# Hybrid decoder step: the first C job of the short convolution inside the last scan chunk, and finals of the last three row tiles behind their own sums

**Profile.** The page is one execution under the profiler, slowest core; times in us unless marked ns, Lnnn a source line. Parts: engine busy times, 40 slices in busy tenths (PEclk is TensorE's granted clock), DMA queues, the critical chain, the costliest instruction groups (busy, mean ns, idle before and its releaser), DMA issues.

```text
span 1312.8 us, 23583 instructions; the slowest of 8 cores (1306.1 to 1312.8 us)
## 1 busy us (share of the span) xinstructions
PE 1260.9 (96%) x8596; PEld 757.0 (58%) x8596; DVE 805.7 (61%) x1110; ACT 602.5 (46%) x1120; POOL 251.1 (19%) x253
## 2 busy tenths in 40 slices
PE   4899999999999999898999999999999999999996
PEld 2455556666666666555666666666666654444443
DVE  5478887557567787867377985556555458321225
ACT  5488775557554667664454344443333210000312
POOL 0100000000003536352564211211111100000020
PEclk9899999999999999988999999999999999999998
DMA  8975545334222322207457667788887649533345
GB/s 236 187 164 129 129 97 107 65 66 72 42 35 46 51 48 50 49 1 166 76 129 149 141 171 186 160 178 159 187 191 167 138 94 257 107 65 65 64 113 212
DMA packets 35991, 155.84 MB, mean 119 GB/s; under 512 B 3869, under 2 KB 9157, under 8 KB 26949
## 3 DMA queue, kind: packets, MB, share of 16 engines
q0 software_dynamic: 20816, 82.39, 38.6%
q1 hardware_dynamic: 14250, 71.56, 16.2%
q10 hardware_dynamic: 812, 0.38, 0.1%
HBM read 209.97 MB, written 27.25 MB: 181 GB/s over the span
## 4 chain that ended last, share of the span: by engine, by line
PE 92%; DVE 3%; issue 2%; ACT 2%; DMA 1%; DVEq 0%; SPq 0%; ACTq 0%
PE ps L507 66%; PE ps L1473 17%; PE ps L755 1%; PE ps L347 1%; PE ps L795 1%; PE ps L784 1%; ACT s_gi L306 1%; PE ps L845 1%; PE ps L632 1%; DMA s_gi<-xs 1%; PE ps L1448 1%; PE ps L371 1%; PE ps L655 1%; PE ps L766 1%; PE ps L780 0%
## 5 line engine op out<-in xcount | busy, mean ns | idle before, releaser
L507 PE MATMUL ps<-s_big,s_Wp 128*128 128x347 bf16 (+2 forms) x4992 | 757.0, 313 | 0.3 <-DVE s_big L1297 0.2
L507 PEld LDWEIGHTS ps<-s_big,s_Wp 128*128 128x128 bf16 x4992 | 486.1, 98 | 261.9 <-issue 2.8
L575 DVE SCALAR_TENSOR_TENSOR s_big<-s_big,s_cvec 128x1040 f32<-128x1040 f32 (+1 forms) x132 | 174.4, 1321 | 39.7 <-ACT s_big L549 30.0
L485 POOL DMA_DIRECT2D s_Wp<-w_cols x124 | 67.2, 544 | 655.6 <-PE ps L507 617.6
L507 PE MATMUL ps<-s_post,s_Wp 128*128 128x512 bf16 x640 | 145.4, 386 | 3.3 <-DVE s_post L334 2.6
L1473 PE MATMUL ps<-s_Wp,s_post 128*128 128x512 bf16 x512 | 112.2, 379 | 1.0 <-ACT s_big L1313 1.0
L1473 PE MATMUL ps<-s_Wp,s_gi 128*128 128x512 bf16 x512 | 111.9, 379 | 0.0
L507 PEld LDWEIGHTS ps<-s_post,s_Wp 128*128 128x128 bf16 x640 | 62.6, 99 | 77.7 <-issue 9.2
L1092 ACT ACTIVATE s_Sf<-s_smp_f 128x128 f32<-128x128 f32 x256 | 87.1, 391 | 25.2 <-DVE s_smp_f L1116 20.4
L1256 DVE TENSOR_TENSOR s_big<-ps,s_big 128x347 f32<-128x347 f32 (+1 forms) x48 | 24.9, 518 | 104.4 <-PE ps L507 104.4
L1473 PEld LDWEIGHTS ps<-s_Wp,s_post 128*128 128x128 bf16 x512 | 49.7, 98 | 62.4 <-issue 3.6
(11 more groups left out here) (277 smaller groups left out, 1336.4 us busy)
## 6 DMA issues: line engine op xcount, KB each, us to landing
s_Wp<-w_cols POOLq DMA_DIRECT2D x124, 512.0 KB, 6.7
s_post<-sssm SPq DMA_DIRECT2D x16, 1024.0 KB, 8.4
ssm_smp<-s_post SPq DMA_DIRECT2D x16, 1024.0 KB, 6.0
s_Wp<-w_out POOLq DMA_DIRECT2D x7, 2048.0 KB, 15.6
s_gi<-xs SPq DMA_DIRECT2D x12, 1024.0 KB, 9.6
s_big<-xs SPq DMA_DIRECT2D x5, 1024.0 KB, 24.8
y_own<-s_big SPq DMA_DIRECT2D x5, 1024.0 KB, 3.9
s_Sf<-xs SPq DMA_DIRECT2D x3, 1024.0 KB, 10.8
```

The lines of the kernel that those rows point to most:

```text
L485: e.dma_start(out=Wp[:, 2048 * s:2048 * (s + 1)], in_=w_cols[col_tile(col)]).then_inc(*d_w[s].dma(j))
L507: ins = e.matmul(bank(bk)[:, 0:c1 - c0], lhsT=Wslot[s][:, kt, :], rhs=src[:, kt, c0:c1], start=(kt == 0), stop=(kt == 15))
L575: e.scalar_tensor_tensor(out=acc[rb][:, lo:hi], in0=raw[rb][:, i + lo:i + hi], scalar=cw(i, ct), in1=acc[rb][:, lo:hi], op0=ALU.mult, op1= ...
```

**Old kernel.**

| what | value |
|---|---|
| time, median of 3 runs | 1313.35 us (1312.91 to 1314.83) |
| the profiled execution: time, span of its slowest core (core 1) | 1314.31 us, 1312.8 us |
| TensorE busy | 1260.9 us, 96% of the span |
| VectorE, ScalarE, GpSimd busy | 805.7, 602.5, 251.1 us |
| TensorE's share of the chain that ended last | 92% |
| projection matmuls (L507) on that chain | 66% of the span |
| median time of a column tile's weights from issue to landing | 6.7 us |
| granted clock of TensorE, 585.0 to 596.6 us | 1.00 |
| granted clock, 596.6 to 605.0 us; 605.0 to 612.0 us | 0.65; 0.69 |
| granted clock, 612.0 to 640.0 us | 1.00 |

**Reference program.**

```python
hn = rmsnorm(u, norm_w)
z_ssd, xbc, dt_raw, z_sc, b_sc, c_sc, h_sc = jnp.split(hn @ w_in, SPLITS, axis=-1)
...
y, new_state = ssd_chunked(...)                       # chunks of 128 rows
y = y.reshape(b, t, D_SSD) * jax.nn.silu(z_ssd)       # gate
y_ssd = rmsnorm(y, ssd_norm_w)
v = c_sc * h_sc                                       # C job times H job
y_sc = b_sc * causal_dwconv(v_full, conv_sc_w)
y_sc = rmsnorm(y_sc * jax.nn.silu(z_sc), sc_norm_w)
out = jnp.concatenate([y_ssd, y_sc], axis=-1) @ w_out
y_prompt = rmsnorm(u + out, final_norm_w)
```

**Patch.** The three blocks of the first C job (f = 0) join the list of the Z blocks: in chunk 7 one goes behind part 5 (ahead of the last two groups' output sums), one behind the state matmuls, and the third after them, all ahead of `fin_pe`. They use the gate's banks 6 and 7, and ScalarE copies them to `zraw[0]` in place of `raw[0]`. `fin_pe` waits for the copy of the third block. The job's weights are loaded in chunk 6. The two remaining SiLUs of the gate come ahead of the first of these copies. At the end, the finals of the tiles 5, 6 and 7 stand directly behind their own sums.

```diff
@@ jobs_and_blocks
-        if kind == "C" and i == 0:
+        if kind == "H" and i == 0:
             holder = {}
...
+            if kind == "C" and i == 0:
+                bank = 6 + n % 2
@@ Z_PARTS, z_steps_pe
-        ... part in ((0, 1, 2, 4) if i < 7 else (0, 1, 2))})
+        ... part in ((0, 1, 2, 4) if i < 7 else (0, 1, 2, 4, 5))})
...
-            for n in range(OF_JOB[JZ][0], OF_JOB[JS][0]):
+            for n in range(OF_JOB[JZ][0], OF_JOB[JS][2] + 1):
@@ ssd_pool
-                if i < 6:
+                if i < 7:
                     w_pool(e, JZ + 4 + 2 * i)
@@ fin_pe
-            e.wait_ge(*act_ev.at(OF_JOB[JS][0] - 1))
+            e.wait_ge(*act_ev.at(OF_JOB[JS][2]))
@@ c_act, h_dve
-                    e.wait_ge(*dve_z.at(7))
-            e.copy(out=raw[0][:, 3 + c0:3 + c1], ...)
+                    e.wait_ge(*act_z.at("sample", 14))
+            e.copy(out=(raw[0][:, 3 + c0:3 + c1] if f else zraw[0][:, c0:c1]), ...)
...
+            cin = raw[0][:, 3 + c0:3 + c1] if f else zraw[0][:, c0:c1]
+            if f == 0:
+                e.wait_ge(*dve_z.at(7))
@@ out_dve
                 out_add_dve(e, 7, ti)
-                if ti != 0 and ti != 5:
+                if ti in LAST_TILES:
+                    out_final_dve(e, ti)
+                elif ti:
                     out_final_dve(e, ti - 1)
...
-            out_final_dve(e, 7)
@@ tensor_program
+            for _ in gate:
+                pass
             fin_pe(e)
             for j in range(JS, JS + 64):
                 for b, n in enumerate(OF_JOB[j]):
                     slot = 3 * (j - JS) + b
-                    proj_pe(e, j, n)
+                    if j > JS:
+                        proj_pe(e, j, n)
                     if slot in (1, 4):
                         turn_smp_pe(e, slot // 3)
@@ scalar_program
                     for _ in range(Z_PARTS.get((i, part), 0)):
-                        z_copy_act(e, next(gate))
+                        if i == 7 and part == 5:
+                            while gated < 16:
+                                z_silu_act(e, gated)
+                                gated += 1
+                        if copied < 48:
+                            z_copy_act(e, next(gate))
+                        else:
+                            c_act(e, JS, next(gate))
                         copied += 1
...
-            while gated < 16:
-                z_silu_act(e, gated)
-                gated += 1
+            for n in gate:
+                c_act(e, JS, n)
             fin_act(e)
...
                     if kind == "C":
-                        c_act(e, j, n)
+                        if f:
+                            c_act(e, j, n)
@@ gpsimd_program
             for j in range(JS, JS + 64):
-                w_pool(e, j)
+                if j > JS:
+                    w_pool(e, j)
```

More of the change, by code:

```diff
@@ L515, in build @@
         Z_PARTS = {(-1, 0): 1}
-        Z_PARTS.update({(i, part): 1 for i in range(8) for part in range(6) if i < 5 or part in ((0, 1, 2, 4) if i < 7 else (0, 1, 2))})
+        Z_PARTS.update({(i, part): 1 for i in range(8) for part in range(6) if i < 5 or part in ((0, 1, 2, 4) if i < 7 else (0, 1, 2, 4, 5))})
         def z_steps_pe(e):
             e.wait_ge(*act_smp.at("spread", 1))
-            for n in range(OF_JOB[JZ][0], OF_JOB[JS][0]):
+            for n in range(OF_JOB[JZ][0], OF_JOB[JS][2] + 1):
                 for _ in proj_steps_pe(e, n):
@@ L1243, in c_act @@
                 else:
-                    e.wait_ge(*dve_z.at(7))
-            e.copy(out=raw[0][:, 3 + c0:3 + c1], in_=bank(bk)[:, 0:c1 - c0]).then_inc(*act_ev(n))
+                    e.wait_ge(*act_z.at("sample", 14))
+            e.copy(out=(raw[0][:, 3 + c0:3 + c1] if f else zraw[0][:, c0:c1]), in_=bank(bk)[:, 0:c1 - c0]).then_inc(*act_ev(n))
         def h_dve(e, j, n):
@@ L1255, in h_dve @@
                 e.wait_ge(*act_gate.at("sv", j - 4))
-            e.tensor_tensor(out=raw[1][:, 3 + c0:3 + c1], in0=bank(bk)[:, 0:c1 - c0], in1=raw[0][:, 3 + c0:3 + c1], op=ALU.mult).then_inc(*dve_ev(n))
+            e.tensor_tensor(out=raw[1][:, 3 + c0:3 + c1], in0=bank(bk)[:, 0:c1 - c0], in1=cin, op=ALU.mult).then_inc(*dve_ev(n))
         def h_act(e, j, n):
@@ L1730, in scalar_program @@
                     e.activation(out=dtS[:, 1, :], in_=dtS[:, 1, :], func=AF.Exp).then_inc(*act_smp("da"))
-            gate = iter(range(OF_JOB[JZ][0], OF_JOB[JS][0]))
+            gate = iter(range(OF_JOB[JZ][0], OF_JOB[JS][2] + 1))
             copied, gated = 0, 0
@@ L1747, in scalar_program @@
                     for _ in range(Z_PARTS.get((i, part), 0)):
-                        z_copy_act(e, next(gate))
+                        if i == 7 and part == 5:
[6 more added lines that the diff above has]
+                            c_act(e, JS, next(gate))
                         copied += 1
                     if part == (4 if i < 0 else 5):
-                        while gated < copied // 3:
+                        while gated < min(16, copied // 3):
                             z_silu_act(e, gated)
                             gated += 1
-            while gated < 16:
-                z_silu_act(e, gated)
-                gated += 1
+            for n in gate:
+                c_act(e, JS, n)
             fin_act(e)
```

**Effect.** Run time went down by 0.50%.

The kernel after takes 1307.79 us, the median of its seven executions (1306.69 to 1307.79 us in four of them, 1330.04 to 1330.92 us in three). Against the kernel before, on the same chip, the ratio is 0.9950 with a 95% interval of 0.9938 to 0.9963, which is 4.9 to 8.1 us of 1313.35 us. In some executions, the profiled one of the kernel after among them (cores 6 and 7), some of the cores had a mean granted clock of about 0.965 or less and a span some 20 us longer or more, and such cores are left out of every comparison of spans and stretches here (the others are called undisturbed). Core 1 is shown of both kernels.

What follows compares the result with a forecast made beforehand. TensorE, busy 96% of the span, was taken to bound the kernel. 1313.35 us less 3.7 at the scan and 1.75 at the end gave 1307.9 us, range 1305.9 to 1310.2.

Steps and rivals of the forecast that it cites:

- The first C block is hidden whole: End of the scan: the block ahead of the last two output groups costs nothing; the last group still starts at 600.56.
- The saving at the scan: End of the scan: three C blocks moved into TensorE's waits start the H job near 612.8, against 616.5: 3.7 us saved.
- the sixteen f32 transposes of the final state: End of the scan, after the wait for the third block's copy: the transposes take 3.65 us at most.
- the 0.58 us by which two C blocks were slow: End of the scan: the first two C blocks take 5.33 us at low clock, where 4.75 would do at full clock.
- The wait for the copy of the third C block: Ahead of the final-state transposes: a new TensorE wait of about 0.55 us.
- the sample transposes: Behind the final-state transposes: no block covers the last state copy, which ends 0.7 us behind; they take 0.45.
- Nothing given back behind the scan: Behind the scan: TensorE's won time reaches the end; VectorE's gate products end at 614.5, before H's first block needs VectorE.
- The end, forecast 1.75 us: Last tiles: with each final behind its own sum, the last square starts near 1303.4, not 1305.15: 1.75 us saved.
- The way to a slower kernel that was named: Inside the scan: late C weights, loaded in chunk 6, hold TensorE 6.7 us, giving 1314.6; slower by over 0.2%: 0.03.

**Why the prediction was right, and which terms were off.**

The time forecast was 1307.9 us and the measured one is 1307.79 us. The direction and the two places are right, but two terms of the sum were mis-sized and one loss was not seen. On core 1 the scan won 0.9 us more than forecast, 0.34 us of it was lost again further on, and the end won 0.27 us less. The errors partly cancel, and that the time agrees within 0.1 us is partly luck.

**Main cause.** At the end of the scan TensorE waited four times for VectorE, 4.44 us in all, and its granted clock fell there from 1.00 to 0.50 (1.2 GHz), where it stayed from 599.2 to 609.0 us. The three C blocks, 7.2 us of work that depends on none of those waits, now stand in the holes; the waits left make 2.78 us, the clock stays at 1.00, and this carries about 4.2 us of the gain. With this part of the change alone the kernel took 0.9967 of the time before (0.9951 to 0.9982), and the stretch from chunk 7's scores to the second sample transposes fell from 36.35 to 31.76 us. The order of the last three finals carries the rest: alone it gave a ratio of 0.9987 (0.9975 to 0.9999).

**The first C block is hidden whole: right.** The last output group waits for VectorE's product, and with the block ahead of it starts at the same time behind the beginning of chunk 7, within 0.05 us.

**The saving at the scan, forecast 3.7 us: it was 4.59 us.** The mis-sized term is the sixteen f32 transposes of the final state: the forecast took them at 3.65 us at most, the time that they had before, and gave the clock only the 0.58 us by which two C blocks were slow. But the transposes too had run at the low clock: the granted clock was 0.50 all through them, it is 1.00 after the change, and they then take 2.08 us. What the clock alone is worth is shown by a kernel in which nothing was moved and the holes were filled with 30 matmuls whose result is thrown away: the clock stayed at 1.00, the transposes took 2.09 us, the first two C blocks 4.92 in place of 5.33 (0.41 us and not 0.58), and the stretch fell by 1.9 us. The other 2.7 us of the 4.59 are, by difference, the useful work that now lies under the waits.

Another way of counting gives the clock more than it paid. Without the waits, the stretch holds 36.35 - 4.44 = 31.91 us of work before and 31.76 - 2.78 = 28.98 after, so 2.9 us of TensorE's time went because instructions run faster. But about 1 us of that stood ahead of the last state matmul, which now waits 0.66 us for VectorE: it ended 18.27 us behind the chunk's scores before and 18.09 us after.

The Trainium skill, "TensorE: Matmul & The Clock Gate", section "What's actually happening", says that the array's clock is gated by how busy the engine has lately been, 1.2 GHz when idle and 2.4 GHz when busy. By that rule, useful work put into the holes pays twice, once for itself and once for what follows it; the trace agrees, with the same sixteen transposes at 3.65 us behind the holes and 2.08 us without them.

**The new waits: the right ones, a little too small.** The wait for the copy of the third C block was put at 0.55 us and took 0.69; the sample transposes, which now have no block ahead of them, were to wait 0.7 us for the last state copy and waited 0.95.

**Nothing given back behind the scan: wrong by 0.34 us.** The forecast let all that TensorE wins there reach the end, since VectorE's gate products would end before the first H block needs VectorE. That was nearly a tie (they ended at 612.28 us on core 1, about when that block did, and VectorE took it up at 612.84), but TensorE had no wait there. About 130 us further on, in the fifth of the sixteen rounds of the short convolution, a projection block now waits 0.38 us for a bank that VectorE has not yet read. VectorE is not behind there in general: on core 1 its instructions up to 1.2 us before that read start 6.8 us earlier than before the change, just as TensorE's do. Then it stands idle for 0.53 us ahead of the read, where it was 0.17 us before, and the profile shows no other engine as the reason. Without the moved C blocks the same 0.53 us stands ahead of the same instruction in the last round (1058.54 us on core 0 of the kernel before), and TensorE runs on there without a wait. So the delay moves with the program to a place where TensorE needs the bank at once; what makes it stays open.

**The end, forecast 1.75 us: 1.48 us.** This is the time from the start of the last three output groups to the issue of the last store, 16.50 us before and 15.02 after. With the order of the finals changed alone, it fell by 1.74 us, as forecast. In the whole change 0.26 us are missing: one VectorE instruction of tile 5 starts 0.24 us late without anything that the profile shows as its reason, and the norms of the tiles 5 to 7 now stand on one chain, where each delay is passed on. Why it starts late stays open.

The way to a slower kernel that was named, weights of the C job coming late in chunk 6, did not happen: TensorE's first C block follows the matmul ahead of it without a wait.

**What to carry to other kernels.**

When work is put into a hole of TensorE, price the hole together with the clock: read the granted clock in windows small enough to show its level, and take also the instructions behind the hole, f32 transposes among them, at the time they show at full clock. In this kernel the clock alone was worth 1.9 us of 4.59. Count only what stands behind the last wait for another engine: instructions that ran faster ahead of such a wait won almost nothing here. And look at the waits that the move brings: here one of 0.95 us, which the moved block had been covering, came into the open, and the moved blocks' own copy added one of 0.69 us.

**What the runs showed of the hardware.**

Work that computes nothing made the kernel faster: 30 thrown-away matmuls, about 4.7 us of TensorE's time (595.67 to 598.05 and 601.87 to 604.16 us), shortened the stretch from 36.35 to 34.45 us. With TensorE busy for 7.14 of 8.40 us in place of 4.04, the granted clock was 1.00 in place of a mean of 0.65. Before, the clock fell from 1.00 to 0.50 between 598.8 and 599.2 us, inside the wait of 1.33 us. A run of sixteen 128-column f32 transposes took 3.65 us, 228 ns each, at a granted clock of 0.50 and 2.08 us, 130 ns each, at 1.00: 1.75 times as long at half the clock. And a VectorE instruction that stood idle for 0.17 us in nearly all of the sixteen rounds of the short convolution stood idle for 0.53 us in one of them: in the fifth with the moved C blocks (seven cores of two kernels) and in the last without them (seven cores of three kernels).
